# A decayed linear-attention scan in a two-layer encoder: two pieces of a head's output work move to other steps of TensorE's program

### Which function is being tuned?

```python
def _gla_chunk(S, xs):
    q, k, v, g = xs
    b = jnp.cumsum(g, axis=2)
    ...
    scores = jnp.einsum('bhtd,bhsd,bhtsd->bhts', q, k, decay)
    o = jnp.einsum('bhts,bhsv->bhtv', scores, v) + jnp.einsum('bhtd,bhdv->bhtv', q * jnp.exp(b), S)
    S_new = jnp.exp(b_last[:, :, 0, :, None]) * S + jnp.einsum('bhsd,bhsv->bhdv', k * jnp.exp(b_last - b), v)
    return S_new, o

def hgrn2_mixer(h, w_in, lb, o_gain, w_out):
    z = (h @ w_in).astype(jnp.float32)
    q, f_fwd, f_bwd, i, gate = jnp.split(z, ...)
    ...
    o = _hgrn_direction(q, v, f_fwd, lb[0], False) + _hgrn_direction(q, v, f_bwd, lb[1], True)
    o = rms_norm(o, o_gain.reshape(N_HGRN_HEADS, HGRN_VAL_DIM)).reshape(B, L, D_HGRN_V)
    o = o * jax.nn.silu(gate)
    return o.astype(h.dtype) @ w_out
```

### What was edited?

In TensorE's program of a head, `o_products` of the previous head moves from step 6 of unit 1 to step 2, behind level 2, which itself moves from step 1 to step 2. `o_turn` moves from step 5 of unit 2 to step 3, behind level 4. (Steps and levels count from 0.) Head 0 has no previous head, and the code of the last head is not touched. So six heads, 1 to 6, have both pieces moved. No other engine's program is changed.

```diff
                 a = 2 if hd else 3
                 part(hg(hd, 0), hx, lx, KT, ALL, {a: [lev[0]], a + 3: [lev[1]]})
-                part(hg(hd, 1), hx, lx, KT, REAL, {1: [lev[2]], 6: [o[0]], 7: [lev[3]]})
-                part(hg(hd, 2), hx, lx, KT, REAL, {3: [lev[4]], 5: [o[1]], 7: [lev[5]]})
+                part(hg(hd, 1), hx, lx, KT, REAL, {2: [lev[2], o[0]], 7: [lev[3]]})
+                part(hg(hd, 2), hx, lx, KT, REAL, {3: [lev[4], o[1]], 7: [lev[5]]})
                 if hd:
                     pe.wait_ge(h_og, 2 * hd)
                 part(hg(hd, 3), hx, lx, KT, ALL, {3: [lev[6]], 7: [lev[7]]})
```

### What does the profiler show before the change?

One profiled execution on the slowest core, in us unless ns is written; L12 is line 12 of the kernel. 1 busy time (PEld: TensorE's weight loads), 2 busy tenths in 40 slices (PEclk: granted clock), 3 DMA queues, 4 the chain that ended last, 5 costly groups with the idle time before them and its releaser, 6 DMA issues.

```text
span 2553.2 us, 46497 instructions
## 1 busy us (share of the span) xinstructions
PE 2513.4 (98%) x18795; PEld 2275.1 (89%) x18795; DVE 1865.8 (73%) x2176; ACT 1035.0 (41%) x1712; POOL 1463.7 (57%) x842
## 2 busy tenths in 40 slices
PE   7999999999999999999999999999999999999998
PEld 7998999999999999999888888888887888878877
DVE  5398887477777877786787676777577776877776
ACT  3116775143333533334344444444334333443333
POOL 3234554358888888863322232224346888899881
PEclk9999999999999999999999999999999999999999
DMA  5010000124444634332111111111113444553431
GB/s 171 25 42 9 0 0 17 50 75 138 142 142 143 250 134 164 126 109 93 43 35 34 35 35 34 43 35 60 65 50 108 141 152 156 194 206 127 162 107 75
DMA packets 179812, 237.94 MB, mean 93 GB/s; under 512 B 9778, under 2 KB 118660, under 8 KB 179622
## 3 DMA queue, kind: packets, MB, share of 16 engines
q1 hardware_dynamic: 165078, 204.08, 24.1%
q10 hardware_dynamic: 14544, 31.15, 3.2%
HBM read 170.80 MB, written 64.40 MB: 92 GB/s over the span
## 4 chain that ended last, share of the span: by engine, by line
PE 86%; DVE 7%; ACT 2%; POOL 2%; issue 1%; DMA 1%; SPq 0%; ACTq 0%; DVEq 0%; POOLq 0%
PE ps L2166 32%; PE ps L2458 11%; PE ps L2501 8%; PE ps L2455 5%; PE ps L2456 5%; PE ps L2498 5%; PE ps L2499 5%; PE ps L2363 3%; PE ps L2324 3%; PE ps L2309 2%; PE ps L2574 2%; PE ps L2540 1%; POOL wop L805 1%; DVE kk L2007 1%; POOL sw L795 1%
## 5 line engine op out<-in xcount | busy, mean ns | idle before, releaser
L2166 PE MATMUL ps<-xh,wsp 128*128 128x348 f32 (+2 forms) x2624 | 623.8, 359 | 8.5 <-DVE xl L1414 7.5
L766 POOL TENSOR_TENSOR wsp<-raw,ones 128x1024 fp32r<-128x1024 f32 x78 | 155.7, 1996 | 710.2 <-PE ps L2166 673.9
L2166 PEld LDWEIGHTS ps<-xh,wsp 128*128 128x128 f32 x2624 | 449.8, 189 | 54.8 <-issue 10.2
L805 POOL TENSOR_TENSOR wop<-sw,wop 128x512 fp32r<-128x512 f32 x196 | 303.0, 1557 | 71.6 <-ACT wop L1054 71.5
L2166 PE MATMUL ps<-xl,wsp 128*128 128x348 f32 (+2 forms) x1312 | 334.4, 352 | 0.0
L805 POOL TENSOR_TENSOR wop<-raw,wop 128x512 fp32r<-128x512 f32 x168 | 276.4, 1645 | 89.5 <-ACT wop L1054 87.7
L1054 ACT ACTIVATE wop<-sw 128x512 fp32r<-128x512 f32 x196 | 123.5, 631 | 336.4 <-POOL sw L795 200.7
L2166 PEld LDWEIGHTS ps<-xl,wsp 128*128 128x128 f32 x1312 | 232.5, 189 | 24.6
L2501 PE MATMUL ps<-oph,wop 128*128 128x512 f32 x784 | 246.2, 394 | 0.9 <-POOL wop L805 0.9
L768 POOL TENSOR_TENSOR wsp<-raw,wsp 128x1024 fp32r<-128x1024 f32 x78 | 207.8, 2664 | 6.1
L2498 PE MATMUL ps<-oph,wop 128*128 128x260 f32 x784 | 205.5, 283 | 2.2 <-ACT acc L1097 1.4
(11 more groups left out here) (349 smaller groups left out, 6358.1 us busy)
## 6 DMA issues: line engine op xcount, KB each, us to landing
raw<-in_w SPq DMA_DIRECT2D x128, 512.0 KB, 4.0
opf<-hidden_operands SPq DMA_DIRECT2D x49, 520.0 KB, 6.1
opf<-hidden_operands SPq DMA_DIRECT2D x49, 512.0 KB, 6.1
raw<-in_c_w_in SPq DMA_DIRECT2D x40, 512.0 KB, 3.9
hidden_operands<-part SPq DMA_DIRECT2D x41, 260.0 KB, 4.8
hidden_operands<-part SPq DMA_DIRECT2D x41, 256.0 KB, 4.2
hidden_operands<-hid ACTq DMA_DIRECT2D x28, 260.0 KB, 2.0
hidden_operands<-hid ACTq DMA_DIRECT2D x28, 256.0 KB, 2.0
```

The source lines that it names most:

```text
L766: nc.gpsimd.tensor_tensor(wsp[:, slot, 0, :], raw[:, slot, :], one, ALU.mult).then_inc(w_high, 1)
L805: nc.gpsimd.tensor_tensor(operand(g, 1), a, operand(g, 0), ALU.subtract).then_inc(t_low, 1)
L2166: ins = M(ps[:, 3 * s + c, 0:n], w(a, k), b(k)[:, c0:c0 + n], start=(k == first and a == 0 and b is xa), stop=(k == last and a == 1))
```

### How long did it take before?

| | |
|---|---|
| median of three runs | 2552.95 us (2552.2 to 2554.98) |
| the profiled execution, its own time | 2554.96 us |
| its span in the profile | 2553.2 us |
| TensorE matmul busy | 2513.4 us, 98% of the span |
| VectorE busy | 1865.8 us, 73% |
| ScalarE busy | 1035.0 us, 41% |
| GpSimd busy | 1463.7 us, 57% |
| mean granted TensorE clock | 0.995 |
| matmuls of the levels, line 2574 | 1215.8 to about 1808 us |

### What did the forecast say?

The prediction took TensorE, 98% busy, to bound the scan. Two waits less the joining saving, 3.0 + 2.8 - 0.4 = 5.4 us a head, made 32 us in six heads: 2585 us, range 2573 to 2592.

### What happened to the run time?

Slower: a run takes 2.2% more time than it did.

The changed kernel takes 2611.31 us (median of 5 runs, 2610.55 to 2612.19) where the kernel before takes 2553.87 us on the same chip: 57.4 us more, a ratio of 1.0223 (95% interval 1.0212 to 1.0234).

What follows compares the result with a forecast made beforehand.

Steps and rivals of the forecast that it cites:

- The side: Whole kernel: the change makes it slower, chance 0.94; same 0.03, faster 0.03.
- The wait in front of the output products: Before `o_products`, heads 1 to 6: TensorE waits for VectorE's store of unit 0, 3.0 us a head.
- VectorE's chain wouldn't move: Before the store of unit 0: VectorE works without a break on a chain that the change doesn't touch.
- The wait in front of the turning: Before `o_turn`: TensorE waits 3.2 us for the normed output, about 0.4 before, so 2.8 us more a head.
- the first stop doesn't hide the second: Between the two waits of a head: level 3 comes later by the first, so both count in full.
- The saving from joining pieces: At both moved places: joining two pieces of small matmuls saves about 0.2 us twice, 0.4 us a head.
- every stall of its in-order program counts: TensorE in the scan: it is 98% busy and bounds it, so stalls add up to 5.4 us a head net.
- the rest of the head stays as it was: Elsewhere in the head: distances from each level to the next work stay the same, so nothing is expected back.
- The rival to the other side: Both places: VectorE is early enough, colliding less with GpSimd; no stall, only joins count, about 2550.5 us; faster had chance 0.03.

### Why was the prediction wrong?

The change was forecast to make the kernel slower by 32 us, 2585 us with 2592 as the upper bound; it is slower by 57.4 us. The side was right, and the size was not.

**Main cause of the measured outcome.** TensorE bounds the scan and runs its program in order. The change has it ask for two of VectorE's results before VectorE, whose order is unchanged, has them. The output products (`o_products`) need VectorE's store of unit 0, which empties the PSUM bank that they write. The turning (`o_turn`) needs the normed output. So it stands still twice in each of six heads, 3.1 us each time, 36.7 us in all (about 1.6 of them were there before). Behind each stop its granted clock is 0.50 for 3 to 6 us, and the matmuls there cost about 23 us more: the output products 13.7 us in six heads (7.0 to 8.3 us each, against 5.37 us behind a shorter stop at full clock), the turning and the projection steps behind it about 9. 35.1 + 13.7 + 9.0 = 57.8 us, against 57.4 measured. With the stops filled by useless matmuls, the clock stayed at 1.00 and the kernel took 2592.1 us, 37.2 more than before; the half clock is therefore an effect of TensorE's standing still, and filling the stops took back 20 of the 57 us.

**The wait in front of the output products: right.** It was forecast as 3.0 us a head, from the end of VectorE's store of unit 0 against the step at which TensorE would ask. It measured 3.1 us, 18.4 us in six heads. That VectorE's chain wouldn't move was right too: with the products alone moved the wait was the same 18.4 us.

**The wait in front of the turning: right.** It was forecast as 3.2 us, 2.8 more than before. It measured 3.05 us, 2.8 more than the 0.27 us of before (the forecast had put that at 0.4). From the start of level 3, whose scores VectorE has to place before it comes to the norm, to the turning it took 10.21 us in both kernels, and TensorE had two steps less to put into it. That the first stop doesn't hide the second was right as well, since level 3 comes later by the first: with the products moved alone the kernel took 27.5 us more, with the turning alone 24.6, with both 57.4, and with both moves each stop had its full length.

**The saving from joining pieces: oversized.** It was forecast as 0.4 us a head. What is left over in the sum of head 2 is 0.2 us: 3.10 + 3.05 - 0.27 for the waits, 1.87 for the products and 1.43 behind the turning make 9.18 us, and the head grew by 8.96. The products lose the same 0.2 us again by starting behind a stop (5.37 against 5.13 us at full clock), so nothing came of the joining on balance. No run took this apart, and it is 1 or 2 us in all.

**The step that failed: "every stall of its in-order program counts", priced by its own length alone, and the statement that the rest of the head stays as it was.** The sum had no term for what matmuls cost behind a stop. Its waits alone come to 35 us as measured, 3 us from the forecast of 32; the missing term is 23 us of matmuls at half clock, and the range of 2573 to 2592 left no room for it. The term doesn't come with every stop. With both pieces one step later there were twelve stops of 1.5 us, the clock stayed at 1.00, and the kernel was slower by 18.3 us, of which 16.2 are the stops' own growth. And with the turning alone moved, one of the six stops of 3.05 us had no half clock behind it.

**The rival to the other side** was that VectorE would be ready early enough in both places because it collides less with GpSimd. It fell: VectorE was busy for 3.12 us of the 3.15 us of the first stop in head 2, on the chain that released it, and its two slow instructions beside GpSimd's work were as slow as before (1.99 and 2.52 us, against 1.98 and 2.56). With the products at step 4, two steps later than in the change, 0.3 us of the stop was left, and the kernel took 2555.8 us, the same as before within 0.1%.

What stays open is when a stop brings the half clock, and for how long. At the products it lasted 6.8 us in heads 1, 3 and 5 with both moves (products of 8.3 us) and 3.4 us in heads 2, 4 and 6 (7.0 us); with the products alone moved the products took 6.8 us in every head. Of 24 stops of 3.05 to 3.1 us in three kernels, 23 had the half clock. The kernel before has such a stretch as well, at the start of the last head's scan, behind two stops of only 1.0 and 1.7 us:

```profile
1786.50:1790.00 3.50, 3.50 (x10) 0.52 1.03 416
```

The same stretch is there after the change (0.50 from 1843.9 to 1847.3 us), so it adds nothing to the 57 us. So the length of a stop alone doesn't decide, and no run took the rule apart. It seems to vary from run to run too: in the four runs with the turning alone moved the mean granted clock was 0.991 three times and 0.994 once, and that one run took 2576.1 us where the others took 2578.5 to 2580.4.

### What carries over to other kernels?

When work of the bounding engine is moved earlier, write down for each operand when its producer finishes and when the consumer would now ask; the difference, times the number of repeats, is the first part of the price, here 35 of 57 us. If TensorE would stand still for about 3 us, look at the granted clock behind it and allow for the matmuls that would run at half clock, here 1.4 to 3.0 us for each stop that had it. Asking a step later can be worth more than the step itself: one step later (1.4 us less at each of two places, 17 us in six heads) brought 2611 us down to 2573 us.

### What did the runs show of the hardware?

- Stops of TensorE of 3.05 to 3.1 us, twelve in one kernel and six in each of two others: at 23 of the 24 the granted clock went to 0.50, for 3.4 us at twenty and for 6.8 us at three. At one it stayed at 1.00. Twelve stops of 1.5 us in another kernel: 1.00 at all of them.
- Two stops of 1.0 and 1.7 us, with 1.6 us of matmuls between them (at the start of the last head's scan, in the kernel before), were followed by 0.50 for 3.4 us. In the kernels with the filled stops and with the pieces one or two steps later, the same two stops were not.
- The price of a stop isn't fixed: the same 46 matmuls took 6.8 us (only the products moved), 7.0 or 8.3 us (both moved), 5.37 us behind a stop of 1.5 us at full clock, and 5.13 us without a stop.
- A DMA burst of 305 GB/s beside the products left them at 5.2 us with a clock of 1.00.
- VectorE's update of one 128x128 state took 0.34 us, and 1.98 to 2.56 us where GpSimd's 128x1024 instructions ran beside it, in the heads looked at; that the one causes the other was not tested.
